# A hybrid attention and expert layer on one core: query-block order in the prompt attention, key turns moved between other products, and a reworked router and output

## The chip, the cores and the metric

The kernel runs on one core of one Trainium2 chip, as one program with one instruction stream for each engine: TensorE (PE, its weight loads PEld), VectorE (DVE), ScalarE (ACT), GpSimd (POOL) and SyncE (SP), which here only issues DMAs. The metric is the device time of one execution in microseconds, lower is better.

## The reference, cut to what matters

One layer over 640 token rows (512 of a prompt, 8 x 16 of samples with 512 cached keys each), width 1024, all float32.

```
h   = rms_norm(x) * (1 + sc1) + sh1
q.. = h @ w_in                      # queries, keys, values of mixers A and B, indexer, gates
A:  indexer scores -> top 64..256 keys of each query -> softmax attention over those
B:  z = q.k/8 ; att = exp(log_sigmoid(z) + sum over later keys s of log_sigmoid(-z)) for keys < query
x1  = x + g1 * ((gate_a * (A @ w_branch_a) + gate_b * (B @ w_branch_b)) @ w_out)
h2  = rms_norm(x1) * (1 + sc2) + sh2
p   = softmax(h2 @ w_router); best group of 4 experts by p + b_router; its top 2 experts
y   = sum over the 2 experts of weight * ((silu(h2 @ gate_e) * (h2 @ up_e)) @ down_e)
out = x1 + g2 * y
```

## The kernel before

All buffers are views of one SBUF tensor `mem` and one PSUM tensor `ps` of 8 banks. The order of work is written out by hand, one stream for each engine. `plan(key, bank)` notes which use of which bank a product is; `may_fill`, `filled`, `result`, `read` and `was_read` turn that into waits on two semaphores for each bank. Four weight slabs of 2 MB (`slab`) are filled by SP in the order of the list `slabs`; slab n may be loaded once `slab_used` shows that slab n - 4 is done with. `own` and `step` make an engine wait for its own earlier write.

The stages, with the times of the profiled execution:

- 0 to 265 us: norms, conditioning, projections, indexer scores.
- 265 to 343 us: **mixer B of the prompt**, 16 units. A unit is one pair of heads and one block of 128 queries; `pair_block(i)` gives pair i // 4 and block 3 - i % 4, so widths of 4, 3, 2, 1 key blocks follow each other four times. TensorE writes the scores (`p_scores`, L1704), ScalarE takes Abs, Exp and Ln of them (L914 to L920), VectorE adds max(z, 0) (L1191) and sums over later key blocks (L1196, up to two adds), and only then signals `sp_ready`; TensorE adds the running sums (`p_cumulate`, L1718), ScalarE takes Exp (L926), TensorE multiplies the values (`p_values`, L1733). TensorE's order in step i is scores of unit i + 1 (which wait for the Exp of unit i - 2, three buffers), sums of unit i - 1, values of unit i - 2. VectorE runs one round of the sample top-k search (L1174, L1175) in each unit too.
- 343 to 430 us: **mixer A**, 24 units (`logits`, `turn_prob`, `values`, L1802 to L1858). Ahead of the first one TensorE turns the cached keys of all 8 samples (`kaT`, L1793), ScalarE copies them out (L945), and TensorE waits for all of it. VectorE meanwhile clears and fills `qa_bd` (L1211 to L1217).
- 430 to 516 us: **mixer B of the samples**, 8 units. In each, TensorE's order is `pair_scores` (L1886), `b_values` of unit i - 2 (L1764), `turn_out`, `scores` (L1746), `cumulate` of i - 1, and last `turn_keys` of unit i + 1 (L1873): four turned key blocks that go through two banks, so the second two wait until ScalarE and VectorE have copied the first two. ScalarE's order is Abs, Exp, Ln, the Exp of unit i - 1, then its two key copies. A unit's cached keys and values are one slab (two DMAs of 1 MB); `rows_of_out` (L1296) frees the slab of unit i - 2 once `b_values` has read it, and SP then loads the slab of unit i + 2.
- 516 to 731 us: gates and branch products. 731 to 806 us: the output projection (`wo`, ten products of 512 columns, L1976).
- to 862 us: **router**. `residual` makes x1, `second_norm` h2 (one step behind), `turn_h2` and `router_logits` run two and three steps behind the `wo` products. Then a chain on VectorE: softmax (Exp on ScalarE, L1034), adding `b_router` (L1400), choice of group and experts, weights of the two experts (L1435 to L1441), counts and prefix sums from TensorE (`cnt`, `pre`), a sum over experts by doubling (L1452 to L1457), slots of the entries (L1466 to L1469), the tables `in_job` and `at_pos` (L1472 to L1478), a float32 product of those (`slots`, L2003) that gives each job of 64 rows its tokens and weights, and the index lists `ids`. `slots_ready` then releases the first gather of h2 rows on POOL (L748) and, on SP, the last weights of expert 2 (L663).
- 862 to 1205 us: experts, 28 jobs; each result is added to `expert_rows` in DRAM by an indirect accumulating DMA (L765).
- 1205 to 1230 us: **output**: SP loads the five tiles of `expert_rows` (L671), VectorE multiplies by g2 and adds x1 (L1519, L1520), SP stores (L674).

Of the kernel before, what the change touches and what calls it, by code (L numbers as in the profile page):

```python
# [78 lines left out]
NCF = 5 * 128 + 16 + 16 + 2 * UNITS + 2 * NT + 4  # L79
# [9 lines left out]
def host_constants():  # L89
# [17 lines left out]
    cf[:, c:c + 2 * NT] = 2 * token  # L107
    c += 2 * NT
# [28 lines left out]
def build(nc, a, o, scratch):  # L137

    ctx = ExitStack()
    with ctx:  # L140
# [49 lines left out]
        entry_token = view(at, 2 * NT)  # L190
        job_end, spare_row = view(at + 2 * NT, UNITS), view(at + 2 * NT + UNITS, 1)
        iota_p = view(at + 2 * NT + UNITS + 1, P)
        row_half = view(at + 2 * NT + UNITS + 1 + P, 1)
# [105 lines left out]
        entry_job, entry_pos = view(rt + 70, 10), view(rt + 250, 10)  # L299
        at_pos = view(O_TMP, 10 * P, "p (c q) -> p c q", q=P)  # L300
        in_job = view(O_TMP + 7168, 10 * 3 * UNITS, "p (c a j) -> p c a j", a=3, j=UNITS)
        dest = view(O_TMP + 1280, UNITS)
        cnt = view(rt + 80, 16); nt = view(rt + 96, 16)
        ends = [view(rt + 128 + 16 * i, 16) for i in range(2)]; base = view(rt + 160, 16)
        brb = view(rt + 274, 16)
# [176 lines left out]
        marks["b_sample"] = list(used)  # L482
        for i in range(NU, NB):
            for j in range(NPAIR):
                plan(("kcT", i, j), 2 if j % 2 == 0 else 5)
            plan(("bO", 4 + i - NU), 6 + i % 2, own_signal=True)
# [14 lines left out]
        plan("slots", 1)  # L501
        marks["e"] = list(used)
# [23 lines left out]
        def read(key, ins):  # L526
# [29 lines left out]
                            "e_out sel_ready jobs_ready slots_ready wo_done".split())  # L556
        gx_ld = [sem(f"gate_half_loaded{g}") for g in range(2)]
# [32 lines left out]
        def bo_group(i):  # L590
            return i // SMP if i < NU else 4 + i - NU

        def pair_block(i):
            return i // SMP, SMP - 1 - i % SMP
# [22 lines left out]
        def _(sp):  # L617
# [44 lines left out]
            sp.wait_ge(h2_st[1], 32)  # L662
            expert_part(2, 2)  # L663
# [15 lines left out]
        def _(pool):  # L679
# [52 lines left out]
            pool.wait_ge(h2_ready, NT)  # L732
            spread(pool, g2, 5120, 1024, g2_ld)

            pool.dma_start(brb, a["b_router"].unsqueeze(0).broadcast_to([P, NE])).then_inc(y_st, 16)
# [33 lines left out]
            pool.sem_inc(y_all, 1)  # L769
            pool.wait_ge(rows_st, 160)  # L770
# [7 lines left out]
        def _(act):  # L778
# [164 lines left out]
            for b in range(DEC_B):  # L943
                r = result(act, ("kaT", b))
                read(("kaT", b), s.activation(kaT[:, b, :], r, ACT.Copy))  # L945
# [4 lines left out]
            for i in range(NA + 2):  # L950
                if i < NA:
# [16 lines left out]
                    act.sem_inc(free[sl], 1)  # L968
                if i >= 2 and i % 2 == 0:
# [25 lines left out]
            for i in range(NU, NB + 1):  # L995
                if i < NB:
# [3 lines left out]
                if i < NB - 1:  # L1000
                    b_keys(i + 1)
# [14 lines left out]
            for t in range(NT + 2):  # L1016
# [5 lines left out]
                if t >= 2:  # L1022
                    u = t - 2
# [1072 lines left out]
```

## Time and profile before

| what | value |
|---|---|
| median of 3 runs | 1232.77 us (1230.63 to 1234.36) |
| profiled execution, its own time | 1231.44 us |
| its span, first to last instruction | 1229.6 us |
| PE busy / DVE / ACT / POOL | 1082.2 / 389.3 / 240.1 / 143.7 us |
| chain that ended last | PE 77%, DVE 7%, ACT 5%, DMA 5%, issue 4% |
| mean granted TensorE clock | 0.949 of full speed |

All times of rows are microseconds from the span's start unless marked ns. In a row of the timeline the columns are start, duration, engine, line, operation, output and input, count, and in brackets the idle time of the engine before it and what ended that. Merged rows ("x16") begin with the first and last until the end of the last. The chain's share of TensorE is large, but it is a mean over stages: the four stages in bold above hold most of what is not TensorE's.

### The profile page before, as it was taken

What the parts mean: (1) busy time and instruction counts of PE and PEld (TensorE: products, weight loads), DVE (VectorE), ACT (ScalarE), POOL (GpSimd) and SP (SyncE); (2) the same over time, 40 slices, a digit from 0 to 9 for tenths busy, and PEclk for the clock granted to TensorE, in tenths of its full rate; (3) what the DMA queues carried; (4) which work ended last, traced back from release to release, by engine and by line L of the source; (5) the groups of instructions that cost most, each with busy time, mean ns of one, the idle gap of its engine ahead of it and who ended that gap; (6) DMA issues with size and microseconds to landing.
All of it is one profiled execution on the core that took longest, in us unless ns stands there. A gap on an engine that the chain in (4) does not pass through costs nothing.

```text
span 1229.6 us, 21481 instructions
## 1 busy us (share of the span) xinstructions
PE 1082.2 (88%) x8615; PEld 726.7 (59%) x8615; DVE 389.3 (32%) x889; ACT 240.1 (20%) x480; POOL 143.7 (12%) x217
## 2 busy tenths in 40 slices
PE   5899999978878968899999999971999999999991
PEld 4445764456545745567767754561777676767670
DVE  2100839946667744300001002335111111111114
ACT  4111241135555324300000001120101010110100
POOL 0000200110000000200000010010222222222220
PEclk9899999999989979989999999965999999999996
DMA  9543763362010016890030028074597896999935
GB/s 344 200 146 121 263 226 119 114 203 92 1 69 1 7 66 246 246 288 8 1 137 1 1 74 304 35 252 167 154 327 256 261 381 202 327 375 382 373 105 188
DMA packets 103029, 217.03 MB, mean 177 GB/s; under 512 B 9477, under 2 KB 17749, under 8 KB 102694
## 3 DMA queue, kind: packets, MB, share of 16 engines
q1 hardware_dynamic: 91446, 184.41, 42.1%
q0 software_dynamic: 11504, 31.52, 9.4%
q8 instruction: 55, 0.90, 0.3%
q14 instruction: 24, 0.20, 0.1%
HBM read 196.86 MB, written 19.05 MB: 176 GB/s over the span
## 4 chain that ended last, share of the span: by engine, by line
PE 77%; DVE 7%; ACT 5%; DMA 5%; issue 4%; POOL 1%; SPq 0%; DVEq 0%; ACTq 0%; POOLq 0%
PE ps L2021 17%; PE ps L1928 10%; PE ps L1596 9%; PE ps L2032 8%; PE ps L1976 6%; PE ps L1939 6%; PE ps L1622 3%; PE ps L1641 3%; PE ps L1570 2%; PE ps L1540 2%; DMA mem<-in_w_branch_b 2%; PE ps L1723 2%; PE ps L2026 1%; ACT mem L926 1%; PE ps L1896 1%
## 5 line engine op out<-in xcount | busy, mean ns | idle before, releaser
L2021 PEld LDWEIGHTS ps<-mem 128*64 128x64 f32 x3584 | 198.3, 138 | 25.7 <-issue 22.3
L2021 PE MATMUL ps<-mem 128*64 128x128 f32 x3584 | 209.5, 275 | 2.9 <-issue 1.0
L1928 PE MATMUL ps<-mem 128*128 128x320 f32 x512 | 139.2, 432 | 1.1 <-DVEq L1311 1.1
L1928 PEld LDWEIGHTS ps<-mem 128*128 128x128 f32 x512 | 97.2, 190 | 41.7 <-issue 1.3
L1596 PE MATMUL ps<-mem 128*128 128x512 f32 (+1 forms) x320 | 113.3, 514 | 1.8 <-ACT mem L886 0.9
L2032 PE MATMUL ps<-mem 128*64 128x512 f32 x448 | 107.1, 597 | 4.6 <-DVE mem L1511 2.5
L1540 PE MATMUL ps<-mem 128*128 128x128 f32 x432 | 63.9, 291 | 32.7 <-DMA mem<-h_rows,mem 9.6
L1596 PEld LDWEIGHTS ps<-mem 128*128 128x128 f32 x320 | 54.1, 190 | 58.6 <-issue 58.6
L1347 DVE TENSOR_TENSOR mem<-mem,ps 128x320 f32<-128x320 f32 x32 | 15.6, 489 | 198.9 <-PE ps L1939 198.9
L1540 PEld LDWEIGHTS ps<-mem 128*128 128x128 f32 x432 | 53.2, 151 | 42.0 <-issue 17.4
L1939 PE MATMUL ps<-mem 128*128 128x320 f32 x256 | 73.5, 446 | 3.1 <-DMA mem<-in_w_branch_b 2.9
L1509 DVE TENSOR_TENSOR mem<-mem,ps 128x128 f32<-128x128 f32 x56 | 16.2, 289 | 188.2 <-PE ps L2021 188.2
L1976 PE MATMUL ps<-mem 128*128 128x512 f32 x160 | 71.0, 605 | 2.1 <-POOL mem L723 2.1
L1939 PEld LDWEIGHTS ps<-mem 128*128 128x128 f32 x256 | 50.2, 197 | 25.3 <-DMA mem<-in_w_branch_b 3.5
L1053 ACT ACTIVATE mem<-ps,mem 128x512 f32<-128x512 f32 x28 | 19.3, 688 | 185.9 <-PE ps L2032 185.9
L2032 PEld LDWEIGHTS ps<-mem 128*64 128x64 f32 x448 | 31.1, 136 | 40.8 <-issue 40.8
L1976 PEld LDWEIGHTS ps<-mem 128*128 128x128 f32 x160 | 30.8, 194 | 40.5 <-issue 40.5
L1010 ACT ACTIVATE mem<-ps 128x320 f32<-128x320 f32 x32 | 14.0, 438 | 191.9 <-PE ps L1928 191.9
L765 POOL DMA_INDIRECT expert_rows<-mem x28 | 44.8, 1602 | 23.3 <-POOL mem L763 23.3
L1511 DVE COPY mem<-ps 128x128 f32<-128x128 f32 x56 | 16.4, 292 | 95.7 <-PE ps L2026 95.7
L1174 DVE MAX8 mem<-mem 128x8 f32<-128x644 f32 (+3 forms) x65 | 40.9, 630 | 2.0
L1622 PE MATMUL ps<-mem 128*128 128x512 f32 x80 | 37.8, 632 | 3.4 <-DVE mem L1109 3.4
(282 smaller groups left out, 1168.8 us busy)
## 6 DMA issues: line engine op xcount, KB each, us to landing
mem<-in_w_exp_gate SPq DMA_DIRECT2D x16, 2048.0 KB, 12.6
mem<-in_w_exp_up SPq DMA_DIRECT2D x16, 2048.0 KB, 18.1
mem<-in_w_exp_down SPq DMA_DIRECT2D x16, 2048.0 KB, 22.4
mem<-in_w_ada SPq DMA_DIRECT2D x12, 2048.0 KB, 13.9
mem<-in_w_in SPq DMA_DIRECT2D x9, 2048.0 KB, 13.3
mem<-in_cache_b_k SPq DMA_DIRECT2D x8, 1024.0 KB, 5.5
mem<-in_cache_b_v SPq DMA_DIRECT2D x8, 1024.0 KB, 7.8
mem<-in_w_out SPq DMA_DIRECT2D x2, 2048.0 KB, 11.8
```

The costliest lines, as they stand in the source:

```text
L765: pool.indirect_dma_start(y_halves, bass.IndirectOffsetOnAxis(ap=idx_out, axis=0), yj, None, compute_op=ALU.add).then_inc(y_st, 16)
L1174: step(v.max(top8, sc))
L1540: last = tr(dst[:, P * k:P * k + P], b, ident)
L1570: last = mm(b[32 * j:32 * j + 32, 0:P], w, x_, start=(k == 0), stop=(k == KD), skip_group_check=True)
L1596: last = mm(b[:, 0:w], hT[:, k, P * t:P * t + P], slab_k[n][:, k, 0:w], start=(k == 0), stop=(k == KD - 1))
L1622: last = mm(b, hT[:, k, P * t:P * t + P], slab_k[n_qa][:, k, :], start=(k == 0), stop=(k == KD - 1))
L1641: last = mm(b[:, 0:320], slab_k[n][:, k, P * m:P * m + P], hT[:, k, 320 * h:320 * h + 320], start=(k == 0), stop=(k == KD - 1))
L1928: last = mm(b[:, 0:320], w[:, k, P * (m % 4):P * (m % 4) + P], hT[:, k, 320 * h:320 * h + 320], start=(k == 0), stop=(k == KD - 1))
L1939: last = mm(b[:, 0:320], slab_4[slab_no[s_] % NSLAB][:, k, P * m:P * m + P], rows_of[:, k, 320 * h:320 * h + 320], start=(k == 0), stop=(k ...
L1976: last = mm(b, mergedT[:, k, P * t:P * t + P], slab_k[sn][:, k, :], start=(k == 0), stop=(k == KD - 1))
L2021: last = mm(b[UNIT * h:UNIT * h + UNIT, 0:P], x_, w[:, k, 256 * h + P * c:256 * h + P * c + P], start=(k == 0), stop=(k == KD - 1), skip_g ...
L2032: last = mm(bank(7)[UNIT * n:UNIT * n + UNIT, :], hidT[c][:, UNIT * h:UNIT * h + UNIT], w[:, 2 * h + c, 512 * n:512 * n + 512], start=(c = ...
```

## The change

Five things change; the diff, cut to its core, follows.

- Prompt units of mixer B go by query block (four units of width 4, then four of width 3, and so on), and their output bank holds one query block of all four pairs. `sp_ready` is given before the sums over later blocks, which have `later_ready` of their own; only the last products of `p_cumulate` wait for it.
- The eight `kaT` turns go one by one into odd steps 3 to 17 of mixer A, on banks 6 and 7; ScalarE copies each one after its Exp.
- In mixer B of the samples, `turn_keys` of the next unit is split, blocks 0 and 1 right behind `pair_scores`, 2 and 3 ahead of `scores`; the copies move forward on ScalarE and VectorE.
- Router: `second_norm` follows its `residual` at once, in two halves; `turn_h2` comes between the two `wo` products of the next step and the logits behind them; `b_router` is loaded early; the Exp and Ln tables are loaded ahead of the wait; the doubling becomes one scan; shift and mask give job and position; tables for the `slots` product are bf16, with the token in two parts; the experts' weights are worked out after `slots_ready` and go through a second, float32, product `slot_w`. SP holds the last part of expert 2 until the first gather has landed and `slot_w` is read.
- Output: POOL stores x1 to the outputs in the router stage; at the end VectorE only multiplies by g2, and POOL adds the tiles to the outputs with accumulating DMAs.

```diff
-        for j in range(NPAIR):
-            plan(("bO", j), 6 + j % 2, own_signal=True)
+        for n in range(SMP):
+            plan(("bO", n), 6 + n % 2, own_signal=True)
-        for b in range(DEC_B):
-            plan(("kaT", b), b)
+        KAT_AT = {4 * (b // 2) + 3 + 2 * (b % 2): b for b in range(DEC_B)}
         for u in range(NA + 3):
+            if u in KAT_AT:
+                plan(("kaT", KAT_AT[u]), 7 - KAT_AT[u] // 2 % 2)
...
         def pair_block(i):
-            return i // SMP, SMP - 1 - i % SMP
+            return i % NPAIR, SMP - 1 - i // NPAIR
...
             sp.wait_ge(h2_st[1], 32)
+            sp.wait_ge(hx_ld, 16)
+            sp.wait_ge(unit_w_ready, 1)
             expert_part(2, 2)
...
-            for t in range(NT):
-                sp.wait_ge(e_out, 100 + t + 1)
-                sp.dma_start(out_rows("y", t), ysum[t]).then_inc(out_st, 16)
-            sp.wait_ge(out_st, 16 * NT)
...
+            pool.dma_start(brb, a["b_router"].unsqueeze(0).broadcast_to([P, NE])).then_inc(y_st, 16)
             pool.dma_start(wr, a["w_router"].rearrange("(k p) n -> p k n", k=KD)).then_inc(wr_ld, 16)
             for t in range(NT):
-                pool.wait_ge(h2_ready, t + 1)
+                pool.wait_ge(h2_ready, 2 * t + 2)
                 pool.dma_start(h2d[P * t:P * t + P, :], h2[t % 2]).then_inc(h2_st[t % 2], 16)
+                pool.dma_start(out_rows("y", t), x1[:, t, :]).then_inc(x1_st, 16)
...
+            pool.wait_ge(x1_st, 16 * NT)
+            for t in range(NT):
+                pool.wait_ge(e_out, 100 + t + 1)
+                pool.dma_start(out_rows("y", t), ysum[t], accum_op=ALU.add).then_inc(out_st, 16)
+            pool.wait_ge(out_st, 16 * NT)
...
+                if i in KAT_AT:
+                    b = KAT_AT[i]
+                    r = result(act, ("kaT", b))
+                    own(s.activation(kaT[:, b, :], r, ACT.Copy))
...
             for i in range(NU, NB + 1):
+                if i < NB - 1:
+                    b_keys(i + 1)
                 if i < NB:
                     b_exp(i)
                 if i > NU:
                     b_att(i - 1)
-                if i < NB - 1:
-                    b_keys(i + 1)
...
+            load_exp_and_ln()
             act.wait_ge(e_in, 1)
             s.activation(R3["aff"], R3["lg"], ACT.Exp).then_inc(e_out, 100)
+            act.wait_ge(entries_ready, 1)
+            s.activation(at_pos, at_pos_b, ACT.Copy).then_inc(at_pos_ready, 1)
+            act.wait_ge(unit_w_ready, 1)
...
                     ins = v.scalar_tensor_tensor(e[:, :, 0:w], zpair(i)[:, :, 0:w], 0.0, e[:, :, 0:w], ALU.max, ALU.add)
+                    ins.then_inc(sp_ready, 1)
                     later = e[:, :, P * q:P * q + P]
+                    if q >= 2:
+                        dve.wait_ge(sp_ready, i + 1)
                     for c in range(q - 2, -1, -1):
-                        step(ins)
                         dst = esum_p[i % 2][:, :, P * c:P * c + P]
                         ins = v.tensor_tensor(dst, e[:, :, P * (c + 1):P * (c + 2)], later, ALU.add)
                         later = dst
-                    ins.then_inc(sp_ready, 1)
+                        if c:
+                            step(ins)
+                        else:
+                            ins.then_inc(later_ready, 1)
...
-            step(v.tensor_copy(ends[0], njobs))
-            for k, d in enumerate((1, 2, 4, 8)):
-                src, dst = ends[k % 2], ends[(k + 1) % 2]
-                own(v.tensor_copy(dst[:, 0:d], src[:, 0:d]))
-                own(v.tensor_tensor(dst[:, d:NE], src[:, d:NE], src[:, 0:NE - d], ALU.add))
-                own.settle()
+            step(v.tensor_tensor_scan(ends[0], njobs, njobs, 0.0, ALU.add, ALU.max))
...
-            step(v.tensor_tensor(found, bcast(job_end, wide, 1), bcast(entries, wide, 2), ALU.is_le))
-            step(v.tensor_reduce(entry_job, found, X, ALU.add))
-            own(v.scalar_tensor_tensor(entry_pos, entry_job, -float(UNIT), entries, ALU.mult, ALU.add))
+            step(v.tensor_copy(entry_slot, entries))
+            own(v.tensor_scalar(entry_job, entry_slot, UNIT.bit_length() - 1, None, ALU.logical_shift_right))
+            step(v.tensor_scalar(entry_pos, entry_slot, UNIT - 1, None, ALU.bitwise_and))
...
+            own(v.tensor_tensor(in_job_w, in_job[:, :, 2, :], bcast(ew.rearrange("p t i -> p (t i)"), wide, 2), ALU.mult))
+            own.settle()
+            dve.sem_inc(weights_ready, 1)
+            r = result(dve, "slot_w")
+            v.tensor_copy(unit_w[:, 0:UNITS], r[:, 0:UNITS]).then_inc(unit_w_ready, 1)
...
-                step(v.tensor_tensor(c, c, g2[t == SMP], ALU.mult))
-                v.tensor_tensor(c, c, x1[:, t, :], ALU.add).then_inc(e_out, 1)
+                v.tensor_tensor(c, c, g2[t == SMP], ALU.mult).then_inc(e_out, 1)
...
             for i in range(NU, NB + 3):
                 if i < NB:
                     pair_scores(i)
+                if i < NB - 1:
+                    turn_keys(i + 1, (0, 1))
                 if NU + 2 <= i < NB + 2:
                     b_values(i - 2)
                 if i - 3 >= NU:
                     turn_out(i - 3)
+                if i < NB - 1:
+                    turn_keys(i + 1, (2, 3))
                 if i < NB:
                     scores(i)
                 if NU < i <= NB:
                     cumulate(i - 1)
-                if i < NB - 1:
-                    turn_keys(i + 1)
...
+            for t in range(NT + 1):
+                for n_, sn in enumerate((n0, n1)):
+                    if t < NT:
                         b = may_fill(("wo", t, n_))
...
                         filled(("wo", t, n_), last)
+                    if n_ == 0 and t >= 1:
+                        turn_h2(t - 1)
...
+            pe.wait_ge(weights_ready, 1)
+            pe.wait_ge(at_pos_ready, 1)
+            b = may_fill("slot_w")
+            for c in range(2 * NT):
+                last = mm(b[:, 0:UNITS], at_pos[:, c, :], in_job_w[:, c], start=(c == 0), stop=(c == 2 * NT - 1))
+            filled("slot_w", last)
```

## Rows read from the trace of the kernel before

**Rows 1.** The chain of waits, prompt units of mixer B: start, duration, what.
```profile
294.14 1.98 PE ps L1723 x4
...
297.47 1.03 ACT mem L926
...
302.89 1.09 PE ps L1714 x16
...
311.51 1.55 PE ps L1723 x3
```
**Rows 2.** Groups by line and form, VectorE, 265 to 343 us.
```profile
L1174 DVE MAX8 mem<-mem 128x8 f32<-128x644 f32 x16 | 13.2, 823 | 0.0
```
**Rows 3.** Timeline where mixer A begins.
```profile
344.36 3.68 PE L1540 MATMUL ps<-mem 128*128 128x128 f32 x32 [1.40 <-DVEq L1209]
345.04 2.00 DVE L1217 COPY mem<-mem 64x128 f32<-64x128 f32 x8
...
350.21 0.42 DVE L1230 TENSOR_REDUCE mem<-ps 128x2 f32<-128x256 f32 x1 [3.17 <-PE ps L1815]
```
**Rows 4.** The chain of waits through one sample unit of mixer B.
```profile
475.15 1.28 PE ps L1896 x16
476.44 1.09 PE ps L1773 x40
...
481.37 0.50 ACT mem L989
...
484.17 1.02 PE ps L1896 x5
```
**Rows 5.** A sample slab's load: timeline of SP, then the landing of `in_cache_b_v`.
```profile
459.65 0.37 SPq L633 DMA_DIRECT2D mem<-in_cache_b_k  x1
...
DMA to landing us min/median/max: 7.7/7.7/7.7
```
**Rows 6.** Timeline of VectorE in the router.
```profile
829.33 0.24 DVE L1400 TENSOR_TENSOR mem<-mem 128x80 f32<-128x80 f32 x1 [1.79 <-DMA mem<-in_b_router]
...
835.85 0.24 DVE L1436 TENSOR_TENSOR mem<-mem 128x80 f32<-128x80 f32 x1
...
837.52 0.17 DVE L1446 COPY mem<-ps 128x16 f32<-128x16 f32 x1
...
838.62 0.18 DVE L1452 COPY mem<-mem 128x16 f32<-128x16 f32 x1
...
839.93 0.18 DVE L1459 TENSOR_TENSOR mem<-mem 128x16 f32<-128x16 f32 x1
...
842.12 0.53 DVE L1472 TENSOR_TENSOR mem<-mem 128x360 f32<-128x360 f32 x1
...
851.03 0.19 DVE L1484 COPY mem<-ps 128x36 f32<-128x36 f32 x1 [4.76 <-issue]
```
**Rows 7.** Timeline of ScalarE, TensorE and POOL in the router.
```profile
825.21 1.28 ACT L1034 ACT_TABLE_LOAD   x1 [7.42 <-DVEq L1394]
...
846.38 4.60 PE L2003 MATMUL ps<-mem 128*128 128x108 f32 x20 [10.05 <-DVEq L1480]
...
853.27 1.06 POOL L748 DMA_INDIRECT mem<-h_rows,mem  x1 [0.91 <-POOL mem L746]
...
860.60 1.09 PE L1540 MATMUL ps<-mem 128*128 128x128 f32 x4 [9.62 <-DMA mem<-h_rows,mem]
```
**Rows 8.** Stretches: us, busy PE, PEld, DVE, ACT, POOL (instructions), granted clock, DMA share, GB/s.
```profile
806.00:862.00 56.00, 22.12 (x122) 21.12 (x120) 24.89 (x111) 6.47 (x11) 7.44 (x15) 0.54 0.66 230
1195.00:1199.00 4.00, 4.00 (x67) 3.56 (x65) 0.58 (x2) 0.28 (x1) 0.40 (x1) 1.00 0.51 66
1192.00:1194.00 2.00, 2.00 (x41) 2.00 (x39) 0.00 (x0) 0.82 (x2) 0.38 (x2) 1.00 0.40 131
780.00:783.00 3.00, 3.00 (x9) 1.33 (x8) 0.28 (x1) 0.00 (x0) 0.30 (x1) 1.00 0.42 175
```
**Rows 9.** The chain of waits, first load of the output stage.
```profile
1210.93 3.52 DMA mem<-expert_rows
```

More of the change, by code:

```diff
@@ L106, in host_constants @@
     token = np.repeat(np.arange(TOK).reshape(NT, P).T, 2, axis=1)
-    cf[:, c:c + 2 * NT] = 2 * token
-    c += 2 * NT
+    cf[:, c:c + 2 * NT] = 128 * (token // 64)
+    cf[:, c + 2 * NT:c + 4 * NT] = 2 * (token % 64)
+    c += 4 * NT
     cf[:, c:c + UNITS] = UNIT * (1 + np.arange(UNITS))
@@ L189, in build @@
         at = O_CF + 545 + UNITS
[L190 to L193, printed above, removed]
+        entry_part = [view(at + 2 * NT * i, 2 * NT) for i in range(2)]
+        at += 4 * NT
+        job_end, spare_row = view(at, UNITS), view(at + UNITS, 1)
+        iota_p = view(at + UNITS + 1, P)
+        row_half = view(at + UNITS + 1 + P, 1)
         ident_b = bview(O_CB, 128)
@@ L501, in build @@
         plan("slots", 1)
+        plan("slot_w", 2)
         marks["e"] = list(used)
@@ L556, in build @@
                             "e_out sel_ready jobs_ready slots_ready wo_done".split())
+        weights_ready, at_pos_ready, unit_w_ready = (sem(n) for n in "weights_ready at_pos_ready unit_w_ready".split())
+        x1_st = sem("x1_st")
+        later_ready = sem("later_ready")
         gx_ld = [sem(f"gate_half_loaded{g}") for g in range(2)]
@@ L968, in _ @@
                     act.sem_inc(free[sl], 1)
+                if i in KAT_AT:
[3 more added lines that the diff above has]
+                    own.settle()
+                    act.sem_inc(free[place[("kaT", b)][0]], 1)
                 if i >= 2 and i % 2 == 0:
@@ L1282, in _, with b_keys @@
             dve.sem_inc(qbbd_ready, 1)
-            def b_keys(i):
-                for j in (1, 3):
+            def b_keys(i, pairs):
+                for j in pairs:
                     r = result(dve, ("kcT", i, j))
@@ L1373, in second_norm @@
                     dve.wait_ge(h2_st[t % 2], 16 * (t // 2))
-                step(v.scalar_tensor_tensor(h2[t % 2], x1[:, t, :], rstd2[:, t:t + 1], m[:, 1024:2048], ALU.mult, ALU.mult))
-                v.tensor_tensor(h2[t % 2], h2[t % 2], m[:, 0:1024], ALU.add).then_inc(h2_ready, 1)
+                for n in range(2):
+                    c = slice(512 * n, 512 * n + 512)
+                    step(v.scalar_tensor_tensor(h2[t % 2][:, c], x1[:, t, c], rstd2[:, t:t + 1], m[:, 1024 + 512 * n:1536 + 512 * n],
+                                                ALU.mult, ALU.mult))
+                    v.tensor_tensor(h2[t % 2][:, c], h2[t % 2][:, c], m[:, c], ALU.add).then_inc(h2_ready, 1)
             def logit_rows(t):
@@ L1379, in logit_rows @@
                 read(("lg", t), v.tensor_copy(R3["lg"][:, t, :], r[:, 0:NE]))
-            for t in range(NT + 3):
+            for t in range(NT + 1):
                 if t < NT:
                     residual(t)
-                if 1 <= t <= NT:
-                    second_norm(t - 1)
-                if t >= 3:
-                    logit_rows(t - 3)
+                    second_norm(t)
+                if t >= 1:
+                    logit_rows(t - 1)
             was_read(dve, ("lg", NT - 1))
@@ L1434, in _ @@
             dve.sem_inc(sel_ready, 1)
-            for i, oh in enumerate((oh1, oh2)):
-                step(v.tensor_tensor(t2, aff, oh, ALU.mult))
-                step(v.tensor_reduce(aw[i], t2, X, ALU.add))
-            step(v.tensor_tensor(den, aw[0], aw[1], ALU.add))
-            step(v.reciprocal(rden, den))
-            for i in range(2):
-                own(v.tensor_tensor(ew[:, :, i], aw[i], rden, ALU.mult))
             dve.wait_ge(h2_st[0], 48)
@@ L1871, in _, with turn_keys @@
             slot_counts("b_sample")
-            def turn_keys(i):
+            def turn_keys(i, pairs):
                 n = slab_wait(("b", i - NU))
                 cbk = slab[n].rearrange("p (w c n) -> p w c n", w=2, c=4)[:, 0]
-                for j in range(NPAIR):
+                for j in pairs:
                     b = may_fill(("kcT", i, j))
@@ L1898, in pair_scores @@
                 last.then_inc(zq_full, 1)
-            turn_keys(NU)
+            turn_keys(NU, range(NPAIR))
             for i in range(NU, NB + 3):
@@ L1969, in router_logits @@
                 filled(("lg", t), last)
-            for t in range(NT + 3):
-                if t < NT:
-                    for n_, sn in enumerate((n0, n1)):
+            for t in range(NT + 1):
+                for n_, sn in enumerate((n0, n1)):
+                    if t < NT:
                         b = may_fill(("wo", t, n_))
```

111 lines of the change are left out of this document (62 added, 49 removed).

## The prediction

> **What bounds the kernel now.** The page's chain gives TensorE 77%, so the question of every edit is whether it shortens a stretch in which TensorE waits. I read, in this order, busy time by stage, the chain of waits inside each stage that the change touches, and there the timeline of each engine; landing times of DMAs last. The experts, the gate products and the `wo` products keep TensorE busy and are not touched, so they keep their time. What is left is a latency loop in the prompt units of mixer B [rows 1, 2], a joint in which TensorE turns keys and waits for VectorE [rows 3], a loop through three engines in the sample units [rows 4, 5], the router, where the granted clock is 0.54, mostly TensorE's lower level of 1.2 GHz, because it has long stood idle [rows 8], and an output stage that starts with loads [rows 9]. Every sum below is against the profiled execution (1231.44 us, span 1229.6); the median of the runs, 1232.77, lies 1.3 above it, and I add that once, at the end.
>
> **Prompt units of mixer B.** No product or pass is removed; only which unit follows which. Before, a group of widths 4, 3, 2, 1 takes 17.4 us (294.14 to 311.51), four groups 69.5 [rows 1]. In the group the wide unit's Abs, Exp, Ln and sums have only a narrow unit's products beside them. After, equal widths follow each other, and the loop is: Exp of unit i - 2, scores of i + 1, running sums of i - 1, its Exp. For width 4 that is 1.3 (scores, 1.09 and the two short bf16 products before them) + 3.3 (sums, 294.14 to 297.45) + 1.03 (Exp) + 0.2 of signals = 5.8 us [rows 1]. The values' products lie beside the Exp. Scaled by the columns (1792, 1280, 768 of running sums) width 3 is 4.4 and width 2 is 3.1. Width 1 would be 1.9, but there VectorE's search round, two passes of 0.82 [rows 2] with 0.1 between, and 0.4 of its own make 2.3. Four of each: 62.4. Gain 7.1. `sp_ready` ahead of the sums gives 0.9 once, at the first unit, since later units have their sums long before TensorE asks; the mismatch where widths change and the last units, which VectorE ends, take it back and a little more. I take -6.5. Bounds: 0, if something that I don't see sets 17.4, and -9.5, all of TensorE's idle time there.
>
> **Key turns into mixer A.** Before, turning takes 3.68 us, copies more, and the first maximum on VectorE is at 350.21. After, TensorE is free at once, but VectorE still clears and fills `qa_bd` and ends at 347.04 [rows 3]: the stall goes, and that fill is late next. Gain 3.1, not 6. The eight turns (0.46 each) now stand in odd steps, where TensorE mostly waits for a copy of ScalarE; ScalarE's copies fall where it waits for VectorE. The last ones meet sample units, where TensorE is full. Bounds 0 and 3.7 (all eight exposed); I take +1.0. The slab of the third sample is freed some 40 us later and still lands well ahead of its use.
>
> **Sample units of mixer B.** A unit takes 9.02 us; 2.80 of it, from the end of the Exp to the next `pair_scores` (481.37 to 484.17), is a key copy, the second two turns, a copy and signals [rows 4]. This goes, and four turns of 0.46 ahead of `scores` come in: 9.02 - 2.80 + 1.84 + 0.1 = 8.2. But the turns are now asked for right behind `pair_scores`, some 5 us earlier in the unit and ahead of `b_values`, on TensorE's queue. From the fifth sample on the slab is loaded only when `b_values` of the unit four earlier has freed it, and the load takes 0.4 + 7.7 = 8.1 us [rows 5]. Freed at 3.4 us of unit 2, it lands at 11.6, and is wanted at 8.2 + 1.3 = 9.5. TensorE waits, and behind it stand `b_values`, which frees the next slab. That closes a loop: 8.1 (load) + 0.92 (two turns) + 1.09 (values [rows 4]) + 0.2 = 10.3 us, longer than the 9.02 of before, for three units after the first, which gets 2.1 of wait: together 10.3 + 3 x 10.3 against 36.1, +5.1. The first three units gain: 3.0 in the first, which then waits for no exponent, and 0.8, so -3.8. Stage: +1.3. Bounds: -6.5 if the load hides, +5.
>
> **Router.** (a) The `wo` stream now holds turns and logits that stood behind it, and one wait of 1.2 us at the first turn; behind its end stand one residual, norm, turn and logits. The sum of products is the same: -0.5 (bounds -2 and +2). (b) The table load of 1.28 goes ahead of the wait [rows 7], and `b_router`, loaded early, no longer adds 1.79 [rows 6]: -3.1. Its cover is the `wo` products. (c) The weights (835.85 to 837.52, 1.7) move behind `slots_ready`; the counts need 0.6 on TensorE, so -1.1. The doubling (838.62 to 839.93) becomes one scan: the trace has none, its bounds are 0.1 and 1.3; by the other operations of 16 elements, 0.2: -1.1. Three table passes (two of 0.53 and a small one) become three small ones: -0.8 [rows 6]. (d) The float32 `slots` product takes 4.6 us in 20 passes [rows 7]; in bf16 it is ten, of 108 columns at 1.2 GHz, 1.1: -3.6. Adding the two parts of the token costs VectorE +0.35. Sum so far -9.85. (e) From there to the first turn of x takes 8.5 us before, the gather 7.2 of it, beside a 2 MB weight load. With that load held back, a gather's bytes move in 2 x 0.40 = 0.80 us [rows 8], so it lands about 4 us after `slots_ready`. But TensorE's queue now has `slot_w` ahead of the turn: weights 2.4 us, then 20 passes at the 0.23 of `slots` [rows 7], 4.6, so the turn starts at 7.1: -1.4, not -4.5. The held load is not wanted for 30 us. Router: -11.2. On POOL five stores of x1 are added to its queue; nobody waits for POOL until the gather.
>
> **Output.** Before, 18.7 us from the first load (1210.93 [rows 9]) to the end. The five loads move 2.6 MB and end near 1218.4; VectorE's multiplications hide beside them. Then the accumulating DMAs. A plain store of 512 KB takes 3 x 0.42 = 1.27 us of all DMA engines, a gather of 256 KB 0.80, an accumulating scatter of 256 KB 4 x 0.51 = 2.03 [rows 8]. Five of 512 KB: at least 6.3 (plain), at most 20.3 (scatter, twice the bytes). Scaled as the plain ones scale, 2.03 x 1.27 / 0.80 = 3.2 each, 16.1; as they queue behind each other and part of a lone one is latency I take 14. End: 1218.4 + 14 + 0.6 = 1233.0, +3.4 (bounds -2.5 and +9.7).
> The row has the add at 2.5 times the gather of as many bytes. The Trainium skill says (Collectives: The Full Stack, section "The bandwidth ceiling: the fold count and why AG ≠ RS ≠ AR") that a reduction is slower by its second source read, not by the add, which halves its bandwidth. By it the five would take 12.7, and the sum below would be 1.3 lower; it speaks against taking a store's price for an accumulating one.
>
> **Sum.** -6.5 - 3.1 + 1.0 + 1.3 - 11.2 + 3.4 = -15.1: 1216.3 for a profiled execution, 1217.6 beside the median.
>
> **Rivals.** (1) The slab loads don't gate: SP's issue or the load is early enough. Then the sample stage gives -6.5 instead of +1.3: 1209.8. For: four slabs; against: 8.1 us of load in a unit of 8.2. Chance 0.10. (2) Accumulation at the scatter's price, 20.3: 1223.9. For: it is the only accumulating row; against: rows of 4 KB, not 2, and five in a queue. 0.20. (3) The order by blocks does nothing (not the mismatch but another loop sets 17.4): 1224.1. For: TensorE is busy most of each group; against: its waits of 1 us stand exactly at the change of width. 0.10. (4) Slower: one mechanism, the accumulating DMAs go one after the other, each with its read, add and write to DRAM exposed. Price: beyond 14 + 15.1 = 29 us for the five it decides the sign; at 8.1 us each, the median landing that a scatter has under the experts' weights, 40.5 gives 1244. For: the program's end waits for them with nothing beside; against: a lone one moves in 2. 0.06. The sum itself, within 4 us: 0.54.
>
> **Numbers.** Predicted 1217.6. The likeliest case's own range is 1213 to 1222; with (1) to (3) it is 1207 to 1227, with (4) outside. A difference under 0.3% (3.7 us) is what this measurement can't tell from none: faster by more 0.91, within 0.03, slower by more 0.06.
>
> **What would show it.** In the changed profile: prompt units of 5.8, 4.4, 3.1 and 2.3 us; the first maximum of mixer A some 10 us earlier and no wait of TensorE for key copies ahead of it; in the sample units TensorE waiting some 2 us for `in_cache_b_v` ahead of the transposes of units 4 to 7, at a period of 10.3; no wait for `in_b_router`; some 11 us less from the last `wo` product to the first expert product, with TensorE, not the gather, last; in the output stage five accumulating stores that take 12 to 20 us. A sample period of 8.2, a gather that ends last or an end within 5 us of VectorE's last multiplication would each prove a step wrong; a time above 1227 would mean that the accumulation, or a lower clock in the expert stage, is of another size than any row lets me see.

## The result, and the profile after

The changed kernel takes 1253.72 us (median of 4 runs, 1253.1 to 1255.37), the kernel before 1231.7 beside it (4 runs, 1228.96 to 1234.36): ratio 1.0189, 95% interval 1.016 to 1.0218. It is slower by 1.9%; the forecast was 1217.6, faster. Profiled execution against profiled execution it is span 1253.6 against 1229.6, +24.0. Where the stages of the two traces begin gives the account. The last column is the difference of the same event in the two traces, after less before, and a step is what it changed by over its stage; both in us:

| Stage | Predicted | Measured | Cumulative |
|---|---|---|---|
| prompt units of mixer B | -6.5 | -9.7 | -9.7 |
| joint to the first maximum of mixer A | -3.1 | -3.0 | -12.7 |
| mixer A with the key turns | +1.0 | -0.5 | -13.2 |
| sample units of mixer B | +1.3 | +6.9 | -6.3 |
| gate products | 0 | +0.6 | -5.7 |
| first `wo` product to last logits copy, router (a) | -0.5 | +28.8 | +23.1 |
| last logits copy to first expert product, router (b) to (e) | -10.7 | -10.8 | +12.3 |
| experts | 0 | -0.1 | +12.2 |
| output stage | +3.4 | +11.8 | +24.0 |

**What came as forecast.** The chain of waits, prompt units (start, duration, what): a step, told by its scores (L1748), takes 5.5 while the running sums are of width 4, 4.2 at width 3, 3.1 at width 2, against the forecast's 5.8, 4.4 and 3.1. The scores run two units ahead of the sums, so those in the first lines below are already of width 3. At width 1 a step takes 1.9 to 2.2 (2.3 forecast). [rows 1] had 17.4 for one of each width.

```profile
289.57 0.87 PE ps L1748 x12
...
295.07 0.87 PE ps L1748 x12
...
308.20 0.65 PE ps L1748 x8
...
312.42 0.65 PE ps L1748 x8
...
315.59 0.65 PE ps L1748 x8
...
318.72 0.42 PE ps L1748 x4
```

The timeline of VectorE where mixer A begins shows the joint: the last group's copy at 333.31 (343.01 before), then the clear and the fill of `qa_bd`, and the first maximum at 337.47, where [rows 3] has 350.21.

```profile
333.31 0.69 DVE L1234 COPY mem<-ps 128x512 f32<-128x512 f32 x1
...
335.33 1.99 DVE L1245 COPY mem<-mem 64x128 f32<-64x128 f32 x8
337.47 0.42 DVE L1258 TENSOR_REDUCE mem<-ps 128x2 f32<-128x256 f32 x1
```

The timeline of the router answers to [rows 6, 7]. The scan takes 0.19, the bf16 `slots` product 1.08 for ten passes, the gather is issued 2.6 us behind the end of the `slots` product, and TensorE's `slot_w` (4.48) stands ahead of the turn of x, so TensorE and not the gather is last, as forecast.

```profile
857.61 0.19 DVE L1477 TENSOR_TENSOR_SCAN mem<-mem 128x16 f32<-128x16 f32 x1
...
863.57 1.08 PE L2044 MATMUL ps<-mem 128*128 128x108 bf16 x10 [7.19 <-DVEq L1500]
...
867.27 1.06 POOL L757 DMA_INDIRECT mem<-h_rows,mem  x1 [0.90 <-POOL mem L755]
...
868.65 4.48 PE L2051 MATMUL ps<-mem 128*128 128x36 f32 x20 [4.00 <-DVEq L1523]
...
872.94 1.09 PE L1574 MATMUL ps<-mem 128*128 128x128 f32 x4
```

**What didn't.** First the output projection. The waits of TensorE from 726 to 848 us (engine, line, waited for: us in total, times, longest) name ScalarE's queue four times. The fifth, of 4.6, stands at the same place and is listed as "issue", a wait for nothing that the profile shows. The kernel before has 0.4 us of waits ahead of its logits.

```profile
PE ps L2009 <- ACTq L1048: 14.8, 4, 4.9
PE ps L2009 <- issue: 4.6, 1, 4.6
```

The timeline of one step, a block t and the logits of block t - 1, shows the order. ScalarE's Square of t (L1036) waits 22.65 us for VectorE's residual of t (L1392), which waits for both `wo` products of t. Only then come the two copies of h2T of t - 1 (L1045), and only then TensorE's logits of t - 1 (L2009), before which it sat idle for 4.58 us. The next `wo` product takes 8.90.

```profile
783.86 0.69 DVE L1392 TENSOR_TENSOR mem<-mem 128x512 f32<-128x512 f32 x1
784.64 1.06 ACT L1036 ACTIVATE mem<-mem 128x1024 f32<-128x1024 f32 x1 [22.65 <-DVEq L1393]
...
786.03 1.29 ACT L1045 ACTIVATE mem<-ps 128x512 f32<-128x512 f32 x2
...
787.49 3.51 PE L2009 MATMUL ps<-mem 128*128 128x16 f32 x16 [4.58 <-ACTq L1048]
...
790.83 8.90 PE L2017 MATMUL ps<-mem 128*128 128x512 f32 x16
```

By groups of this stretch (busy us, mean ns of one | idle before): 19.4 us of waits ahead of the logits (0.4 before), 79.2 for the `wo` products (71.0 before), 17.3 for the logits (14.1 before). That is 19.0 + 8.2 + 3.2 = 30.4. The turns of h2 and the waits ahead of them give back 0.3 and 1.3, which leaves the 28.8 of the table. The 8.2 and the 3.2 are the lower clock: the granted clock of 771 to 796 us is 0.86, and the 3.51 of sixteen logit products behind the wait stand beside 1.69 at full clock in an experiment below.

```profile
L2017 PE MATMUL ps<-mem 128*128 128x512 f32 x160 | 79.2, 655 | 2.1 <-POOL mem L731 2.1
...
L2009 PE MATMUL ps<-mem 128*128 128x16 f32 x80 | 17.3, 366 | 19.4 <-ACTq L1048 14.8 <-issue 4.6
```

Second, the sample units. In the chain of waits the loop of the forecast is there, at 11.6 to 12.6 us a unit and not 10.3: load, two turns, values, release. Both TensorE terms are longer than the forecast took them (1.09 to 1.97 for 0.92, 1.77 to 2.34 for 1.09), at granted clocks of 0.78 to 0.90 in these units, where the kernel before had 1.00 from 453 us on. The load is 7.7 to 8.4, near the 7.7 of [rows 5].

```profile
463.67 1.97 PE ps L1574 x8
465.64 1.84 PE ps L1809 x40
...
467.55 0.37 SPq L643
...
467.96 7.99 DMA mem<-in_cache_b_v
...
475.99 1.09 PE ps L1574 x8
477.08 2.33 PE ps L1809 x40
...
479.49 0.37 SPq L643
```

Third, the end. Stretches (us, busy PE, PEld, DVE, ACT, POOL, granted clock, DMA share, GB/s): while VectorE multiplies the loads run at 422 GB/s; the accumulating stores alone move 197 to 215 GB/s with every DMA engine busy; then, from about 1244, nothing at all is on record until the span ends at 1253.6.

```profile
1228.00:1230.00 2.00, 0.00 (x0) 0.00 (x0) 1.94 (x2) 0.00 (x0) 1.44 (x2) 0.50 1.03 422
...
1236.00:1238.00 2.00, 0.00 (x0) 0.00 (x0) 0.00 (x0) 0.00 (x0) 0.00 (x0) 0.50 1.09 215
...
1242.00:1244.00 2.00, 0.00 (x0) 0.00 (x0) 0.00 (x0) 0.00 (x0) 0.00 (x0) 0.50 0.79 156
1244.00:1246.00 2.00, 0.00 (x0) 0.00 (x0) 0.00 (x0) 0.00 (x0) 0.00 (x0) 0.50 0.00 0
1246.00:1250.00 4.00, 0.00 (x0) 0.00 (x0) 0.00 (x0) 0.00 (x0) 0.00 (x0) 0.50 0.00 0
```

### The profile page after: what moved, and what is told of

It reads as the page before. It is cut to its first block, busy times and chain, and to the rows that moved or that the text cites. A ratio compares the mean times of both kernels' runs of the same rounds, so it can differ in the third digit from the quotient of the medians.

```text
span 1253.6 us, 21530 instructions
## 1 busy us (share of the span) xinstructions
PE 1094.6 (87%) x8620; PEld 734.7 (59%) x8625; DVE 384.8 (31%) x889; ACT 243.1 (19%) x481; POOL 150.6 (12%) x227
## 3 DMA queue, kind: packets, MB, share of 16 engines
q0 software_dynamic: 12944, 36.77, 10.8%
## 4 chain that ended last, share of the span: by engine, by line
PE 76%; DMA 7%; DVE 7%; ACT 4%; issue 3%; SPq 1%; POOL 0%; DVEq 0%; ACTq 0%; POOLq 0%
PE ps L2068 16%; PE ps L1969 10%; PE ps L1630 9%; PE ps L2079 8%; PE ps L1980 6%; PE ps L2017 4%; PE ps L1656 3%; PE ps L1574 3%; PE ps L1675 3%; DMA mem<-in_cache_b_v 3%; PE ps L1604 2%; DMA mem<-in_w_branch_b 2%; DMA mem<-in_x_sample 2%; PE ps L1757 1%; PE ps L2009 1%
## 5 line engine op out<-in xcount | busy, mean ns | idle before, releaser
L1969 PEld LDWEIGHTS ps<-mem 128*128 128x128 f32 x512 | 97.2, 190 | 41.7 <-issue 1.3
L1574 PE MATMUL ps<-mem 128*128 128x128 f32 x432 | 69.4, 303 | 28.1 <-DMA mem<-in_cache_b_v 9.3
L1630 PEld LDWEIGHTS ps<-mem 128*128 128x128 f32 x320 | 54.1, 190 | 58.6 <-issue 58.6
L1574 PEld LDWEIGHTS ps<-mem 128*128 128x128 f32 x432 | 56.3, 158 | 42.5 <-DMA mem<-in_cache_b_v 10.4
L2017 PE MATMUL ps<-mem 128*128 128x512 f32 x160 | 79.2, 655 | 2.1 <-POOL mem L731 2.1
L1980 PEld LDWEIGHTS ps<-mem 128*128 128x128 f32 x256 | 49.8, 195 | 26.3 <-DMA mem<-in_w_branch_b 4.7
L2017 PEld LDWEIGHTS ps<-mem 128*128 128x128 f32 x160 | 33.2, 213 | 42.6 <-issue 42.6
L1656 PE MATMUL ps<-mem 128*128 128x512 f32 x80 | 38.1, 637 | 3.4 <-DVE mem L1130 3.4
```

The lines of the kernel that those rows point to most:

```text
L1574: last = tr(dst[:, P * k:P * k + P], b, ident)
L1630: last = mm(b[:, 0:w], hT[:, k, P * t:P * t + P], slab_k[n][:, k, 0:w], start=(k == 0), stop=(k == KD - 1))
L1656: last = mm(b, hT[:, k, P * t:P * t + P], slab_k[n_qa][:, k, :], start=(k == 0), stop=(k == KD - 1))
L1969: last = mm(b[:, 0:320], w[:, k, P * (m % 4):P * (m % 4) + P], hT[:, k, 320 * h:320 * h + 320], start=(k == 0), stop=(k == KD - 1))
L1980: last = mm(b[:, 0:320], slab_4[slab_no[s_] % NSLAB][:, k, P * m:P * m + P], rows_of[:, k, 320 * h:320 * h + 320], start=(k == 0), stop=(k ...
L2017: last = mm(b, mergedT[:, k, P * t:P * t + P], slab_k[sn][:, k, :], start=(k == 0), stop=(k == KD - 1))
```

## Experiments

Each ran on a chip beside the kernel before. The first six start from the changed kernel.

**ScalarE's order.** In its loop over the blocks the copies stand ahead of the Square:

```diff
 for t in range(NT + 1):
-    if t < NT:   # wait x1_ready, Square, Sqrt of t
-        ...
     if t >= 1:   # wait h2T of t - 1, two copies
         ...
+    if t < NT:
+        ...
```

> The changed kernel with one edit: in the loop of the output projection ScalarE makes the two copies of h2T of block t-1 before the Square of block t, not behind it. Theory (queue order): the 28.8 us that the stretch from the first wo product to the last logits copy grew by are the wait of the copies behind a Square that itself waits for both wo products and the residual of the next block, four to five times 4.6 to 4.9 us of idle TensorE, and the half clock that follows each; then the idle times go, the stretch is 5 x 17.7 us and a last serial turn, 95 to 101 us instead of 121.4, the kernel ends at 1227 to 1233. Rival (the interleaving itself): VectorE's residual and norm of a block and the turns between the two wo products hold TensorE whatever ScalarE's order, the stretch stays above 112 us and the kernel above 1243.

Measured: 1227.84 us, ratio to the kernel before 0.9983 (0.9966 to 1.0); span 1222.7. From the first `wo` product (724.88) to the end of the last logits copy (817.54) it is 92.7 us instead of 121.5, and 92.7 in the kernel before. TensorE's waits for ScalarE are one of 0.8. The chain of waits is now TensorE without a gap:

```profile
765.79 6.87 PE ps L2017 x16
772.66 1.69 PE ps L2009 x16
774.35 6.96 PE ps L2017 x16
781.31 0.87 PE ps L1574 x8
```

So the 28.8 us are ScalarE's order, idle time and clock together; moving five lines gives them back. By the ratios of the whole kernels it is 25 us, (1.0189 - 0.9983) x 1231.

**Turns behind the values.** TensorE's turns (0, 1) of the next sample unit, behind `b_values`:

```diff
-    if i < NB - 1: turn_keys(i + 1, (0, 1))
     if NU + 2 <= i < NB + 2: b_values(i - 2)
+    if i < NB - 1: turn_keys(i + 1, (0, 1))
```

> The changed kernel with the turns of the key pairs 0 and 1 of the next sample unit put behind the values of the unit before the last, not ahead of them. Theory (slab loop): the values release the slab whose next load the turns of the following unit wait for, so with the turns ahead of the values the loop is load 8.4 + turns 2.0 + values 2.3 = 12.1 us, at a lower clock because TensorE waits in it; with the turns behind the values the load has a whole unit of slack less the turns, the loop is no longer the bound, the period falls to 9.0 to 9.5 us in the last five units: 8 to 12 us less, 1242 to 1246. Rival (bandwidth of the loads or the longer queue of TensorE itself): the period stays at 11.5 us or more, under 3 us less, 1250 to 1254.

Measured: 1252.47 us, 1.0162 (1.0133 to 1.0191), span 1251.6. The theory fell: the time is the rival's. TensorE still waits for the load, 7.3 us in four times against 9.3, and from load to load it is 10.6 to 11.6 us. The chain shows why, and it is neither of the rival's reasons but a second way round:

```profile
463.95 1.11 PE ps L1574 x8
465.08 0.70 DVE mem L1315
...
466.42 0.37 SPq L643
466.83 7.65 DMA mem<-in_cache_b_v
474.52 1.50 PE ps L1574 x8
```

The values are done early now, but it is VectorE that releases the slab, in the function that copies the output rows, and in its queue that function stands behind its copy of the key pair 1 of the next unit (L1315), which waits for the very load.

**Both queues.** The same, and on VectorE:

```diff
-    if i < NB - 1: b_keys(i + 1, (1,))
     if NU <= i - 2 < NB: rows_of_out(i - 2)     # releases the slab
+    if i < NB - 1: b_keys(i + 1, (1,))
```

> The changed kernel with two edits in the loop over the sample units: TensorE turns key pairs 0 and 1 of the next unit behind the values, and VectorE releases the slab and copies the rows of the output before it copies key pair 1 of the next unit, not behind. Theory (two queues in the slab loop): with the turns alone moved, the loop closed through VectorE (load 8.3, turns 1.1, copy 0.7, release: 10.6 us a unit); with the release first nothing of the next unit stands between the values and the load, TensorE never waits for a slab, the period is the units' own 9.0 us or less and the stage from the first scores to the load of b_r is 72 to 78 us instead of 85.3: 8 to 13 us less, 1240 to 1246. Rival (the transfer itself bounds: 1 MB in 8 us at a DMA share of one half): the period stays at 10 us or more, less than 4 us gained, 1249 to 1254.

Measured: 1241.65 us, 1.0068 (1.0046 to 1.0091), span 1243.3. From the first `pair_scores` to the load of `b_r` 72.5 us, where the changed kernel has 85.3 and the kernel before 78.4. The mean granted clock of this stretch is 0.99. The timeline of TensorE has the scores 8.5 to 9.6 us apart, and waits for a load of under 1 us:

```profile
438.74 1.28 PE L1935 MATMUL ps<-mem 128*32 128x512 f32 x16 [0.92 <-ACT mem L940]
...
447.26 1.28 PE L1935 MATMUL ps<-mem 128*32 128x512 f32 x16 [0.92 <-ACT mem L940]
...
450.61 1.09 PE L1574 MATMUL ps<-mem 128*128 128x128 f32 x8 [0.97 <-DMA mem<-in_cache_b_v]
```

The forecast's 8.2 for a unit whose load doesn't gate was 0.3 to 1.4 short; the loop was real, and two queues held it.

**Plain stores from GpSimd.** The output stage stays with GpSimd, but VectorE adds x1 and the stores don't accumulate:

```diff
-    pool.dma_start(out_rows("y", t), ysum[t], accum_op=ALU.add)
+    pool.dma_start(out_rows("y", t), ysum[t])
...
-    v.tensor_tensor(c, c, g2[t == SMP], ALU.mult).then_inc(e_out, 1)
+    step(v.tensor_tensor(c, c, g2[t == SMP], ALU.mult))
+    v.tensor_tensor(c, c, x1[:, t, :], ALU.add).then_inc(e_out, 1)
```

> The changed kernel with plain final stores from the same GpSimd queue: VectorE adds the residual as in the kernel before, the DMA doesn't accumulate; the early stores of the residual stay. Theory A (accumulation): the half rate (205 to 215 GB/s) and the 10 us at the end in which nothing moves both belong to the accumulating DMA; without it the five stores land as those of the kernel before, 1241 to 1244. Theory B (queue): the half rate is the accumulation's, the 10 idle us belong to GpSimd's software queue or its end; the tail stays, 1248 to 1252. Rival C: GpSimd's queue itself moves at the half rate, nothing changes, 1252 to 1255.

Measured: 1254.8 us, 1.0194 (1.0176 to 1.0212). By its time this is rival C, but the trace says B: the stores move at full rate (512 KB within 2.9 us of the issue, 8.6 with the addition) and follow VectorE's ten passes one by one. The loads start 1.3 us later in this execution, so the stage is to be compared from there: from the issue of the first load to the end it takes 28.1 us, against 30.5 with the addition and 18.7 in the kernel before. Against the addition on VectorE the accumulation costs 2.4 of the 11.8. The last data move at 1242.9, and the empty tail is there as in the changed kernel, 9.6 us. So the tail doesn't belong to the accumulation.

```profile
1242.00:1244.00 2.00, 0.00 (x0) 0.00 (x0) 0.00 (x0) 0.00 (x0) 0.00 (x0) 0.50 0.41 166
1244.00:1246.00 2.00, 0.00 (x0) 0.00 (x0) 0.00 (x0) 0.00 (x0) 0.00 (x0) 0.50 0.00 0
```

**The old output stage.** The changed kernel with SyncE's stores, VectorE's add, and neither early stores of x1 nor accumulation (the diff of the output stage, backwards).

> The changed kernel with the output stage of the kernel before: VectorE adds the residual, SyncE stores, no early stores of x1, no accumulation. Expected by both theories of the output's end: the 11.8 us by which the stretch from the first load of the sums to the end grew come back, 1241 to 1243. Rival: the early stores of the residual in the router stage cost or gave something as well, then more than 1.5 us off 1241.9.

Measured: 1244.57 us, 1.0119 (1.0098 to 1.014), span 1241.0: 12.6 less than the changed kernel by the traces, 8.6 by the ratios ((1.0189 - 1.0119) x 1231). The median lies 1.6 above the expected range, and by its number the rival, a cost or gain of the early stores, would hold. The trace has the answer: from the first load (1222.17) to the end it is 18.8 us, the 18.7 of the kernel before again, and the loads start 0.9 earlier than in the changed kernel. The output stage gives back its 11.8, and the early stores cost at most that 0.9.

**A probe at the end.** ScalarE waits for the five final stores as GpSimd does, then makes a copy of one element per partition.

```diff
+    act.wait_ge(out_st, 16 * NT)
+    s.activation(ssum2[:, 0:1], ssum2[:, 1:2], ACT.Copy)
```

> The changed kernel and one tiny copy on ScalarE that waits, as GpSimd does, until all five final stores have signalled. It dates the signal. Theory A (late signal): the last packet moves at 1243.5 and the signal of a store from GpSimd's queue comes with it or up to 2 us later; the copy stands at 1243 to 1246 and the 10 us behind it are GpSimd's own end of program after a recent DMA. Theory B: the signal itself comes late, the copy stands within 1 us of the end, 1252 to 1254. The time is that of the changed kernel in both, 1252 to 1256.

Measured: 1262.26 us in one execution (span 1260.4), above the expected range. The loads of the output already start 6.8 us later than in the changed kernel, for a reason that I didn't look for, so the distances count: from the first load to the end it is 30.5 us, as there. The last packets move at about 1250.8; the timeline has the copy at

```profile
1251.40 0.20 ACT L1078 ACTIVATE mem<-mem 128x1 f32<-128x1 f32 x1 [28.11 <-DMA out<-mem]
```

which is 21.5 us behind the first load, and the end is 9.0 us behind it. The signal comes 0.6 us behind the last data; it isn't late. What follows lies behind GpSimd's last wait.

**Is it the DMA, or the wait?** Two edits of the kernel before, whose output stage stays as it was. In one GpSimd only waits, in the other it makes one small store (512 B to scratch rows of h2) and waits for that.

```diff
     pool.wait_ge(kb_st[1], 32)
+    pool.wait_ge(out_st, 16 * NT)          # the one
...
+    pool.wait_ge(e_out, 100 + NT)          # the other
+    pool.dma_start(h2d[0:1, 0:128], ysum[0][0:1, 0:128]).then_inc(zeros_st, 16)
+    pool.wait_ge(zeros_st, 112)
```

> The kernel before, and GpSimd also waits for the five final stores, with no DMA of its own at the end. Theory A (the end after a recent GpSimd DMA): nothing changes, 1231 to 1234. Theory B (GpSimd ends 9 us after its last wait, whatever it did): 1238 to 1243.

> The kernel before, and GpSimd writes 512 B to the scratch rows of h2 after the last residual add of the output stage, and waits for it; the final stores stay with SyncE. Theory A (the end after a recent GpSimd DMA, about 9 us behind its signal): the store is issued 3 us before the old end, signals about 1 us before it, and the kernel ends 7 to 9 us later, 1238 to 1241. Theory C (it takes 2.6 MB in GpSimd's queue, not one descriptor): within 2 us of before, 1231 to 1234.

Measured: 1242.59 us, 1.0085 (1.0056 to 1.0115), with the wait; 1240.94 us, 1.0086 (1.0057 to 1.0115), with the store. My theory A for the first fell: a wait without any DMA costs as much. With the store, the profiled execution has it issued at 1221.13, the last data at about 1222.7 and the end at 1232.6. With the wait alone the last data move at about 1230.6 and the end is 1240.9. The two spans differ by what lies ahead of the output stage; from the first load to the end they are 28.0 and 28.2 us, where the kernel before has 18.7.

```profile
1230.00:1232.00 2.00, 0.00 (x0) 0.00 (x0) 0.00 (x0) 0.00 (x0) 0.00 (x0) 0.50 0.26 107
1232.00:1236.00 4.00, 0.00 (x0) 0.00 (x0) 0.00 (x0) 0.00 (x0) 0.00 (x0) 0.50 0.00 0
1236.00:1242.00 6.00, 0.00 (x0) 0.00 (x0) 0.00 (x0) 0.00 (x0) 0.00 (x0) 0.50 0.00 0
```

So whichever engine waits last decides: if it is GpSimd, the kernel ends some 9 us behind that wait; if it is SyncE, 0.9 us behind the last data (1228.7 of 1229.6 in the kernel before, 1240.1 of 1241.0 with the old output stage). What GpSimd does in that time no view shows.

**Three repairs together.** The changed kernel with ScalarE's order, the release first, and the old output stage.

> The changed kernel with all three repairs: ScalarE's copies of h2T before the Square, the slab released first in the sample units, the output stage of the kernel before. What is left of the change: prompt units by query block, key turns in the causal units, key turns split in the sample units, turns inside the output projection, the router chain. Theory: the terms add up: 1231.2 less 13.2 (prompt and causal units), less 0 to 7 (sample units), less 0 to 2 (output projection), less 10.7 (router chain): 1199 to 1208. Rival (gains given back at a lower clock or behind the b_r load): 1212 or more.

Measured: 1201.87 us, 0.9739 (0.9711 to 0.9768), span 1201.7. The three repairs' stages add up: 1253.6 less 28.8, 12.8 (85.3 to 72.5) and 11.8 is 1200.2. Three variants of it, each with one part of the change undone, price that part in a clean setting.

The sample units in the order of the kernel before, on all three engines:

> As the kernel with all three repairs, but with the sample units in the order of the kernel before on TensorE, ScalarE and VectorE (four turns behind the running sums, no split). Theory: the sample stage takes the 78.4 us of the kernel before and the split order with the early release is 1 to 6 us better than that: 1205 to 1209 here. Rival (the split order gives nothing even without the slab loop): within 1 us of the kernel with the three repairs or below it.

Measured: 1207.01 us, 0.9787 (0.9753 to 0.9821). The first `pair_scores` stands at 423.1 and the `b_r` load at 503.3, 80.2 us, against 71.7 with the repairs. The split order is worth 8.5 us of the stage once its loop is open. Of the whole kernel it is 5.1 by the medians and 5.9 by the ratios, whose intervals overlap a little. In the change as it stood it cost 6.9.

The loops of the output projection in the order of the kernel before, on all engines:

> The kernel with all three repairs, but with the loops of the output projection, the residual, the second norm, the turns of h2 and the logits in the order of the kernel before on TensorE, VectorE and ScalarE. It prices the reorder itself when ScalarE's queue doesn't spoil it, against 1201.9 for the kernel with the three repairs. Theory: the prediction's term (0.5 us gained by the reorder, bounds 2 lost and 2 gained) was right for the reorder and wrong only in ScalarE's queue: 1200 to 1204. Rival: the earlier turns are worth the one serial turn and logits at the end that the old order has as a tail, 3 to 6 us: 1205 to 1208.

Measured: 1199.86 us, 0.975 (0.9723 to 0.9777), the fastest median of all, and no different from the repaired order's 0.9739. From the first `wo` product to the end of the last logits copy 92.9 us, against 93.5: the reorder is worth nothing.

The prompt units by head pair, as before (the split wait for the later keys' sums stays):

> The kernel with all three repairs, but with the prompt units ordered by head pair, as in the kernel before (the split wait for the sum over later keys stays). Theory: the order by query block gives most of what the prompt stage gained (9.7 us by the traces, 6.5 predicted) and the 3 us of the causal units' first wait: 6 to 11 us more, 1208 to 1213. Rival (the split wait gives most of it, or the b_r load hides it): under 3 us more, 1202 to 1205.

Measured: 1207.13 us, 0.9814 (0.9785 to 0.9842): 5.3 us above by the medians, 9.2 by the ratios. The last copy of the prompt stage stands at 338.15, against 333.07 with the order by blocks and 343.01 in the kernel before: 5.1 for the order, 4.9 for what else changed there, of which the split wait is the only edit I know. TensorE's waits in the stage bear both out. In the kernel before they are (us in total, times, longest):

```profile
PE ps L1710 <- ACT mem L926: 6.1, 7, 1.1
PE ps L1723 <- DVE mem L1196: 5.9, 4, 2.8
```

Here the running sums wait for VectorE once, for 1.3 us, so the split wait takes 4.6; the scores' seven waits for ScalarE's Exp are 6.1 us as before. With the order by blocks those seven are one of 1.1. So the order gives about half of what the prompt stage gained and not most of it, as I had expected.

## Why the prediction was wrong

**The failed step is router (a).** It said "The sum of products is the same: -0.5 (bounds -2 and +2)". The sum of products was the same, and the reorder is indeed worth about nothing (0.6 us lost by the traces). But I followed the moved products through TensorE's queue and VectorE's and not through ScalarE's, where the copies that the logits now need at once stand behind a Square that needs the next block's residual. Before, the same order did no harm, because the copies were those of two blocks earlier and logits came a block later still. The step measured +28.8, fourteen times its bound: 19.0 of waits and the rest because TensorE's clock fell to its lower level in and behind each. With ScalarE's order mended the stretch takes 92.7 us. No rival held it. The one slower rival, with a chance of 0.06, was the accumulating DMAs one by one, and they didn't do that; nor was it the accumulation or the clock of the expert stage, which the prediction would have blamed for a time above 1227: the experts took 0.1 us less than before.

**Output: the accumulation was sized right, the end was missed.** From the first load's issue to the last signal it is 21.5 us by the probe, where the step had 18.7 + 3.4 = 22.1 to the end. The accumulating stores ran at 197 to 215 GB/s beside some 400 for plain ones. The Trainium skill (Collectives: The Full Stack, section "The bandwidth ceiling: the fold count and why AG ≠ RS ≠ AR") tells of a collective's reduction at half the bandwidth of a copy, and the trace agrees for these stores. The 9 us behind the signal are the end of GpSimd, to which the change had moved the last wait. No row of before could price it: there GpSimd has only old waits left once it lets the loads start, 18.7 us ahead of the end. That the bound of +9.7 came near the 11.8 is luck; it was the price of another thing, a slower addition.

**Sample units: right loop, wrong size, and half of it.** 10.3 us were forecast, 11.6 to 12.6 measured: I took full-clock durations for the turns and values, in a loop of which waiting TensorE is a part. At the granted clock they cost 1.4 to 2.3 us a unit more. And the loop had a second closing, through VectorE's queue, which the forecast didn't see and the first repair ran into.

**Right.** The prompt stage by its mechanism, with 3.2 us more gain than taken; by the last experiment the order gave 5.1 of it, where I had 5.6, and the early signal, if nothing else acts beside it, 4.9, where I had 0.9: the running sums of width 4 wait for VectorE in each of the four groups, not once. The 69.5 us for four groups were misread too: the first takes 19.0 (its running sums start at 275.11), not 17.4. The joint (-3.0 for -3.1). The router's chain to the tenth (-10.8, where the steps (b) to (e) add up to -10.75), with each of its waits as described. With the two queue orders mended and the stores with SyncE the same change is 2.6% faster than before.

## What to carry to other kernels

When work moves on one engine, write down for each of the others the order in which its queue takes the matching work, and look for an instruction that waits for something newer standing ahead of one that somebody needs now; the release of a buffer is such an instruction too. Price a loop in which TensorE waits at the clock that it will then have, not at that of the rows. And look at which engine makes the last wait of a program: here SyncE's end is short and GpSimd's is not.

## What the runs showed of the hardware

A kernel whose last wait is GpSimd's ends about 9 us behind it (9.0 behind a dated signal; 9.6 to 10.3 behind the last data of four others; 9.5 us more from the first load to the end on the kernel before with a bare wait), while one whose last wait is SyncE's ends 0.9 us behind the last data. A store of 512 KB from GpSimd's queue lands in 2.9 us plain and, queued behind others, in a median of 8.6 accumulating. After each idle stretch of 4.6 to 4.9 us in the output projection, sixteen logit products took 3.0 to 3.6 us instead of 1.7, and where sixteen of 512 columns followed, they took 8.7 to 9.9 instead of 6.9.
